# Loop order of the dense units: row chunk outermost, K tiles inside

## The edit

Most units call a new helper `by_chunk`: chunk outside, then K tile, then product. A bank's accumulation is finished before the next bank is begun. Units whose K tiles arrive one by one keep `products` (the first gate of each feed-forward, the first odd unit, the first tiles of the output projections and of the last down), and unit 7 of the odd output projection keeps it too, for its signal after four K tiles. `products` itself also runs its chunks outside now, within one K tile. Callbacks in the middle of a unit count steps of one chunk and one K tile (24 per unit) and stand at the same place in the unit's time. In the output projection the loop is one turn shorter and units 6 and 7 are written out.

```diff
         def products(s, k, nk, wh, wl, xh, xl):
 
-            for n, (w, x) in enumerate(((wh, xh), (wh, xl), (wl, xh))):
-                for c, (a, width) in enumerate(CHUNKS):
+            for c, (a, width) in enumerate(CHUNKS):
+                for n, (w, x) in enumerate(((wh, xh), (wh, xl), (wl, xh))):
                     last = nc.tensor.matmul(PS[:, 3 * s + c, 0:width], w, x[:, a:a + width],
                                             start=(k == 0 and n == 0), stop=(k == nk - 1 and n == 2))
+            return last
+
+        def by_chunk(s, terms, after=None):
+
+            for c, (a, width) in enumerate(CHUNKS):
+                for k, (wh, wl, xh, xl) in enumerate(terms):
+                    for n, (w, x) in enumerate(((wh, xh), (wh, xl), (wl, xh))):
+                        last = nc.tensor.matmul(PS[:, 3 * s + c, 0:width], w, x[:, a:a + width],
+                                                start=(k == 0 and n == 0), stop=(k == len(terms) - 1 and n == 2))
+                    if after:
+                        after(c * len(terms) + k)
             return last
...
             def even_unit(u):
...
-                for k in range(KT):
-                    last = products(s, k, KT, whi[:, s, k, :], wlo[:, s, k, :], xn0[0][:, k, :], xn0[1][:, k, :])
-                    if after:
-                        after(k)
-                last.then_inc(S("in_mm"), 1)
+                by_chunk(s, [(whi[:, s, k, :], wlo[:, s, k, :], xn0[0][:, k, :], xn0[1][:, k, :]) for k in range(KT)],
+                         after).then_inc(S("in_mm"), 1)
...
+                def later_unit(u, s):
+                    reached(pe, l, f"{t}_lo", u + 1)
+                    pe.wait_ge(S("fin_h"), c0 + u - 1)
+                    rows = [n for n in range(HK)] if l == 1 else []
+                    terms = [(whi[:, s, (n + HK * l) % KT, :], wlo[:, s, (n + HK * l) % KT, :], x[0][:, k, :], x[1][:, k, :])
+                             for n, k in enumerate(rows + o["ks"])]
+                    by_chunk(s, terms).then_inc(S(f"{t}_mm"), 1)
...
-                with pe.Fori(1, 4) as j:
+                with pe.Fori(1, 3) as j:
                     for s in range(2):
-                        unit(2 * j + s, s, whi, wlo, c0 + 2 * j + s - 1)
+                        later_unit(2 * j + s, s)
+                later_unit(6, 0)
+                if l == 0:
+                    later_unit(7, 1)
+                else:
+                    unit(7, 1, whi, wlo, c0 + 6)
...
                 def up(s, ps, count, after=None):
 
                     reached(pe, l, f"{t}_uplo", count)
-                    for k in range(KT):
-                        last = products(ps, k, KT, b.uphi[:, s, k, :], b.uplo[:, s, k, :], x[0][:, k, :], x[1][:, k, :])
-                        if after:
-                            after(k)
-                    last.then_inc(S(f"{t}_upmm"), 1)
+                    by_chunk(ps, [(b.uphi[:, s, k, :], b.uplo[:, s, k, :], x[0][:, k, :], x[1][:, k, :]) for k in range(KT)],
+                             after).then_inc(S(f"{t}_upmm"), 1)
...
+                def down_tile(k, ps):
+
+                    c = slice(k * P, (k + 1) * P)
+                    return by_chunk(ps, [(b.dhi[:, n, c], b.dlo[:, n, c], b.hhi[:, n, :], b.hlo[:, n, :]) for n in range(2)])
...
-                        down_products(k, (k + 1) % 2, (0, 1)).then_inc(S(f"{t}_dnmm"), 1)
+                        down_tile(k, (k + 1) % 2).then_inc(S(f"{t}_dnmm"), 1)
...
             def odd_unit(u, s, free, after=None):
                 reached(pe, 1, "in_lo", u + 1)
                 if free is not None:
                     reached(pe, 1, "in_ev", free)
-                for k in range(KT):
-                    if free is None:
-                        pe.wait_ge(S("fin_lo"), 8 + k + 1)
-                    last = products(s, k, KT, whi[:, s, k, :], wlo[:, s, k, :], xn1[0][:, k, :], xn1[1][:, k, :])
-                    if after:
-                        after(k)
-                last.then_inc(S("in_mm"), 1)
+                by_chunk(s, odd_terms(s), after).then_inc(S("in_mm"), 1)
```

More of the change, by code:

```diff
@@ L306, in norm_bcast_after, with after @@
         def norm_bcast_after(pe, n):
-            def after(k):
-                if k == 3:
+            def after(j):
+                if j == 11:
                     norm_pe_bcast(pe, n, 0)
                     norm_pe_bcast(pe, n, 1)
-                if k == 5:
+                if j == 17:
                     norm_pe_bcast(pe, n, 2)
@@ L1057, in ffn_first_hi @@
                 else:
-                    reached(act, 1, "pq_mm", 7)
+                    reached(act, 1, "pq_mm", 2)
                 nc.scalar.copy(b.uphi[:, 0], graw[:, :, 0:P]).then_inc(S(f"{t}_uphi"), 1)
@@ L1970, in first_unit, with last_rows_after @@
                 last.then_inc(S("in_mm"), 1)
-            def last_rows_after(k):
-                for f in FILLS_LAST.get(k, ()):
+            def last_rows_after(j):
+                for f in FILLS_LAST.get(j // 3, ()) if j % 3 == 2 else ():
                     to_rows(f)
@@ L2200, in first_gate, with down_products @@
                     last.then_inc(S(f"{t}_upmm"), 1)
-                def down_products(k, ps, ns):
+                def down_products(k, ps, n):
                     c = slice(k * P, (k + 1) * P)
-                    for n in ns:
-                        last = products(ps, n, 2, b.dhi[:, n, c], b.dlo[:, n, c], b.hhi[:, n, :], b.hlo[:, n, :])
-                    return last
+                    return products(ps, n, 2, b.dhi[:, n, c], b.dlo[:, n, c], b.hhi[:, n, :], b.hlo[:, n, :])
+                def down_tile(k, ps):
+                    c = slice(k * P, (k + 1) * P)
+                    return by_chunk(ps, [(b.dhi[:, n, c], b.dlo[:, n, c], b.hhi[:, n, :], b.hlo[:, n, :]) for n in range(2)])
                 def down(i):
@@ L2227, in down_last @@
                         reached(pe, l, f"{t}_{'gv'[k]}ext", 2 * NB)
-                        down_products(k, k, (0,))
+                        down_products(k, k, 0)
                     reached(pe, l, f"{t}_hlo", 2 * NB)
                     for k in range(2):
-                        down_products(k, k, (1,)).then_inc(S(f"{t}_dnmm"), 1)
+                        down_products(k, k, 1).then_inc(S(f"{t}_dnmm"), 1)
                     for k in range(2, KT):
                         pe.wait_ge(S("fin_h"), 8 * f["n"] + k - 1)
-                        down_products(k, k % 2, (0, 1)).then_inc(S(f"{t}_dnmm"), 1)
+                        down_tile(k, k % 2).then_inc(S(f"{t}_dnmm"), 1)
                 def edges_to_rows():
@@ L2342, in _, with odd_terms, first_odd_unit @@
             ffn(FFN[0])
+            def odd_terms(s):
+                return [(whi[:, s, k, :], wlo[:, s, k, :], xn1[0][:, k, :], xn1[1][:, k, :]) for k in range(KT)]
+            def first_odd_unit():
+                reached(pe, 1, "in_lo", 1)
+                for k, (wh, wl, xh, xl) in enumerate(odd_terms(0)):
+                    pe.wait_ge(S("fin_lo"), 8 + k + 1)
+                    last = products(0, k, KT, wh, wl, xh, xl)
+                last.then_inc(S("in_mm"), 1)
             def odd_unit(u, s, free, after=None):
@@ L2348, in odd_unit @@
                     reached(pe, 1, "in_ev", free)
-                for k in range(KT):
-                    if free is None:
-                        pe.wait_ge(S("fin_lo"), 8 + k + 1)
-                    last = products(s, k, KT, whi[:, s, k, :], wlo[:, s, k, :], xn1[0][:, k, :], xn1[1][:, k, :])
-                    if after:
-                        after(k)
-                last.then_inc(S("in_mm"), 1)
+                by_chunk(s, odd_terms(s), after).then_inc(S("in_mm"), 1)
             pe.wait_ge(S("fin_h"), 15)
-            odd_unit(0, 0, None)
+            first_odd_unit()
             norm_pe_stats(pe, 2)
@@ L2482, in late_products, with early_scores @@
                         nc.tensor.matmul(PS[:, c, 0:width], wt[:, 0, n, :], y, start=(n == 0 and m == 0), stop=False)
-            def early_scores(k):
-                if k == 2:
+            def early_scores(j):
+                if j == 8:
                     pe.wait_ge(S("oi_kds"), 1)
```

## What the kernel has to compute

```python
h = rmsnorm(x, g)                       # (rows, 1024)
z = h @ w_in                            # 2048 columns in layer 0, 1280 in layer 1
x = x + mixer(z) @ w_out                # (1024, 1024)
up = rmsnorm(x, g2) @ w_up              # (1024, 5632): gate and value
c = conv_b + sum(ext[:, j:j + S] * conv_w[j] for j in range(3))   # ext = history of 2 rows, then up
gate, val = split(c, 2)
x = x + (silu(gate) * val) @ w_down     # (2816, 1024)
```

## The kernel as it stood

| what | value |
|---|---|
| time, median of 3 (lowest to highest) | 2424.42 us (2423.51 to 2424.62) |
| the profiled execution: time, span | 2423.64 us, 2421.8 us |
| TensorE matmul busy, count | 2366.1 us (98%), 15001 |
| TensorE weight load busy, count | 2287.4 us (94%), 15001 |
| VectorE, ScalarE, GpSimd busy | 1375.6 us, 805.1 us, 218.1 us |
| chain that ended last: TensorE, of which line 241 | 93%, 80% of the span |
| mean granted TensorE clock | 0.993 |

### One profiled run, no edit

The page is one execution under the profiler, slowest core; times in us unless marked ns, Lnnn a source line. Parts: engine busy times, 40 slices in busy tenths (PEclk is TensorE's granted clock), DMA queues, the critical chain, the costliest instruction groups (busy, mean ns, idle before and its releaser), DMA issues.

```text
span 2421.8 us, 36427 instructions
## 1 busy us (share of the span) xinstructions
PE 2366.1 (98%) x15001; PEld 2287.4 (94%) x15001; DVE 1375.6 (57%) x1943; ACT 805.1 (33%) x1432; POOL 218.1 (9%) x145
## 2 busy tenths in 40 slices
PE   8998898999999999999999999999999999999998
PEld 7998676999999999999999977999999999999997
DVE  4444666655555555555565677446555555555557
ACT  5333566432222222222235587222222222222224
POOL 3445001000000000000012044000000000000003
PEclk9999899999999999999999999999999999999999
DMA  5112100211111111111102110121111111101102
GB/s 157 54 50 76 34 14 10 70 53 53 52 35 44 42 35 52 52 42 44 35 1 66 30 30 2 53 70 53 52 35 52 52 35 49 38 35 52 52 1 76
DMA packets 108802, 111.13 MB, mean 46 GB/s; under 512 B 3448, under 2 KB 98719, under 8 KB 108716
## 3 DMA queue, kind: packets, MB, share of 16 engines
q1 hardware_dynamic: 103780, 107.47, 14.0%
q10 hardware_dynamic: 4936, 2.47, 0.4%
HBM read 99.98 MB, written 9.42 MB: 45 GB/s over the span
## 4 chain that ended last, share of the span: by engine, by line
PE 93%; DVE 3%; ACT 2%; issue 1%; POOL 1%; POOLq 0%; ACTq 0%; DVEq 0%
PE PS L241 80%; PE PS L376 2%; PE PS L2047 2%; PE PS L2469 1%; PE PS L2081 1%; PE PS L2406 1%; PE PS L2065 1%; PE PS L2300 1%; PE PS L2425 1%; PE PS L2249 1%; PE PS L1968 1%; PE PS L2501 0%; PE PS L1950 0%; PE PS L303 0%; DVE nm L1463 0%
## 5 line engine op out<-in xcount | busy, mean ns | idle before, releaser
L241 PE MATMUL PS<-xhi,uphi_f 128*128 128x384 f32 x2064 | 456.2, 329 | 0.5 <-issue 0.5
L241 PE MATMUL PS<-xhi,uplo_f 128*128 128x384 f32 x2064 | 454.9, 328 | 0.0
L241 PE MATMUL PS<-xlo,uphi_f 128*128 128x384 f32 x2064 | 454.9, 328 | 0.0
L241 PEld LDWEIGHTS PS<-xhi,uphi_f 128*128 128x128 f32 x2064 | 352.5, 188 | 1.6 <-issue 0.7
L241 PEld LDWEIGHTS PS<-xhi,uplo_f 128*128 128x128 f32 x2064 | 352.6, 188 | 0.0
L241 PEld LDWEIGHTS PS<-xlo,uphi_f 128*128 128x128 f32 x2064 | 352.5, 188 | 0.0
L1670 DVE TENSOR_TENSOR resid<-PS,resid 128x768 f32<-128x768 f32 x320 | 216.8, 719 | 181.8 <-PE PS L241 181.8
L241 PE MATMUL PS<-hhi_f,dhi_f 128*128 128x384 f32 (+1 forms) x1008 | 223.1, 329 | 2.6 <-DVE hlo_f L1341 2.6
L241 PE MATMUL PS<-hhi_f,dlo_f 128*128 128x384 f32 (+1 forms) x1008 | 222.6, 329 | 0.0
L241 PE MATMUL PS<-hlo_f,dhi_f 128*128 128x384 f32 (+1 forms) x1008 | 222.6, 329 | 0.0
L1076 ACT COPY edge<-ext_f 128x4 f32 (+1 forms) x86 | 17.1, 198 | 530.3 <-DVE ext_f L1596 530.3
(11 more groups left out here) (335 smaller groups left out, 3330.8 us busy)
## 6 DMA issues: line engine op xcount, KB each, us to landing
graw<-in_w_up SPq DMA_DIRECT2D x22, 1024.0 KB, 5.1
vraw<-in_w_up SPq DMA_DIRECT2D x22, 1024.0 KB, 5.0
draw<-in_w_down SPq DMA_DIRECT2D x22, 1024.0 KB, 4.9
wraw<-in_w_in_even SPq DMA_DIRECT2D x16, 512.0 KB, 3.8
wraw<-in_w_in_odd SPq DMA_DIRECT2D x10, 512.0 KB, 4.2
out_y_prompt<-yN SPq DMA_DIRECT2D x8, 512.0 KB, 3.8
xnat<-in_x_prompt SPq DMA_DIRECT2D x3, 1024.0 KB, 6.1
op_raws<-in_w_out_odd SPq DMA_DIRECT2D x12, 256.0 KB, 3.1
```

Source lines behind the costliest of these rows:

```text
L241: last = nc.tensor.matmul(PS[:, 3 * s + c, 0:width], w, x[:, a:a + width], start=(k == 0 and n == 0), stop=(k == nk - 1 and n == 2))
```

## A guess before measuring

The prediction took TensorE's matmul start interval as the bound. 156.5 units at 0.17 us each made 26.6 us, taken as 26 us off, giving 2398 us, range 2391 to 2408 us.

## On the chip

Run time went down by 0.61%.

The changed kernel takes 2410.86 us (median of 5, 2408.48 to 2413.16) against 2424.42 us (median of 5, 2422.88 to 2429.12). The ratio is 0.9939, 95% interval 0.9928 to 0.9951: a gain of 13.6 us, by the interval 11.9 to 17.5 us.

The account below looks back on a forecast made before the run.

Parts of the forecast that it names:

- TensorE's cadence is the bound, and only the order matters: First feed-forward, 600 to 1000 us: TensorE matmuls fill 400.00 of 400 us, one every 166.5 ns; counts stay, only order moves.
- The waits stay where they were: At the end of each unit the waits and the signal keep their place, so no buffer comes free later.
- The old order pays a price at each change of bank: In old-order units, each change of bank seems to have a small price, 2.4 ns per matmul.
- 0.17 us saved per unit of 72 matmuls: Last value unit of each feed-forward: 11.83 us against 12.00 for the old-order unit before; applied to 156.5 units, 26.6 us.
- no bubble shows where this unit changes chunk: In the last value unit, already in the new order, no gap was seen at a change of chunk.
- A down tile saves a quarter of a unit: Down tiles: 166 of 168 change, each counted as a quarter of a unit, 41.5 units at 0.17 us.
- a little less: Down tiles change bank every six matmuls, so may give less; the total was lowered from 26.6 to 26 us.
- The projections save as the up units do: Input and output projections: 31 of 33 units change, each saving 0.17 us like an up unit.
- 26 us forecast: Whole kernel: 84 up, 41.5 down-tile and 31 projection units at 0.17 us make 26.6 us, taken as 26.
- The rival, a pipeline refilled at each chunk start: At 852 chunk starts, 0.167 us each, 142 us more; 2540 us with the 26.6 us saved; chance of slower 0.02.

## Looking back

### Why the direction was right and the size too large

The main cause of the 13.6 us: a TensorE that runs without a pause starts a 384-column matmul every 173.3 ns and a 320-column one every 146.7 ns as long as the width stays, and pays extra where the width changes. The old order ran 384, 384, 320 in turn and paid 6.7 ns in each of the 24 rounds of a unit, 12.00 us per unit where steady intervals make 11.84; the new order changes width once per unit and back, 20 ns, 11.86 us. Two kernels show that it is the width. The old order left as it was, but with three chunks of 384 columns (64 of the columns made twice), ran at 173.3 ns throughout (49.92 us for four units of 72). The new kernel with its two 384-column banks filled in turn, a change of bank at each matmul, kept every interval of the new order, and took 2410.4 us.

- **TensorE's cadence is the bound, and only the order matters: right.** Both kernels keep TensorE busy through 400 of 400 us in the first feed-forward, with 2402 and 2425 matmuls in them, 166.5 and 164.9 ns each; no wait was gained or lost there.

- **The waits stay where they were: nearly.** Ahead of the first down tile of each layer a pause of 0.4 us stands that the kernel before did not have; it delays the next start by 0.57 us, 1.1 us in both layers. The waits for weights that VectorE prepares grew from 0.2 to 1.0 us in the projections, where TensorE now arrives earlier.

- **The old order pays a price at each change of bank: wrong.** It was read off from one unit that already ran in the new order, where bank and width change together. With two equal banks in turn the intervals stayed at 173 ns.

- **0.17 us saved per unit of 72 matmuls: this is the step that failed first.** It came from the one unit of the kernel before that already had the new order, timed at 11.83 us from its first start to the first start behind it. That unit followed an old-order one and so began without the slow intervals that a return from 320 to 384 brings; the return it caused itself fell into the work behind it and was not counted. The trace of before had it in its second instance, right behind the last value unit of layer 1 (timeline: start us, length us, engine, line, operation, shape, count):

```profile
2373.68 0.31 PE L2300 MATMUL PS<-xlo,uphi_f 128*128 128x320 f32 x1
2373.83 0.31 PE L2300 MATMUL PS<-xhi,uplo_f 128*128 128x320 f32 x1
2373.97 0.34 PE L2249 MATMUL PS<-hhi_f,dhi_f 128*128 128x384 f32 x1
2374.15 0.34 PE L2249 MATMUL PS<-hlo_f,dhi_f 128*128 128x384 f32 x1
2374.32 0.35 PE L2249 MATMUL PS<-hhi_f,dlo_f 128*128 128x384 f32 x1
2374.51 0.34 PE L2249 MATMUL PS<-hhi_f,dhi_f 128*128 128x384 f32 x1
2374.69 0.34 PE L2249 MATMUL PS<-hlo_f,dhi_f 128*128 128x384 f32 x1
2374.87 0.33 PE L2249 MATMUL PS<-hhi_f,dlo_f 128*128 128x384 f32 x1
```

  Five intervals take 0.90 us where five of 173.3 ns are 0.87. The forecast's reading that no bubble shows where this unit changes chunk held for 384 to 320 only. Measured in the changed kernel, a unit of 72 takes 11.86 us and saves 0.14: the 84 up units are worth 11.8 us in place of 14.3.

- **A down tile saves a quarter of a unit: the largest miss.** It was weighed by its matmuls (18 of 72), and "a little less" took off 0.6 us in all. But what is left to pay is a sum per unit of work, not per matmul: a tile has six rounds to save (40 ns) and pays the same 20 ns for its own change and return. It went from 3.000 to 2.980 us, 0.020 and not 0.0425: 166 x 0.020 = 3.3 us in place of 7.1. Reversing the chunk order in every second unit, which halves the returns, gave back 10 ns per unit and per tile and moved the slow intervals away from the units' starts; the kernel took 2405.6 us.

- **The projections save as the up units do: too much.** The even and odd input projections and the odd output projection, 28 units, saved 1.4, 0.5 and 0.7 us in the trace: 2.6 us, where 28 x 0.17 would be 4.8. In the even input projection most units saved 0.12 to 0.16 us, as the up units do; what is missing in the others went mostly into longer waits for VectorE, at one unit for its weights (0.53 us in place of 0.19), at another for a tile that it transposes (0.7 in place of 0.4).

- **The sum: 26 us forecast, 13.6 measured.** At the prices of the loops the up units and down tiles are worth 11.8 + 3.3 = 15.1 us; the two feed-forwards show 12.2. Of the difference, 1.1 us are the new pauses ahead of the first down tiles and 1.6 us a stretch of half clock (1.2 GHz) at the start of the second feed-forward, which the profiled execution of the changed kernel had and that of the kernel before had not: some 12 matmuls at 1608 us started 0.32 and not 0.173 us apart. All stages that changed show some 15 us, and between 16 and 17 without that half clock. This lies within the measured 11.9 to 17.5; the forecast's 26 us does not, and 2410.86 us lies 2.9 us above its range of 2391 to 2408. No part of the shortfall has to be put on the clock: in other runs both kernels had mean granted clocks of 0.990 to 0.992, and the profile of the old order with three equal widths has a half clock at the start of the second feed-forward too. At the end of the profiled execution the clock fell twice more, and the last down tiles of layer 1 took 3.1 us longer than before. The pause ahead of them was 2.21 us in both kernels; why the clock fell in one and not in the other was not settled.

- **The rival, a pipeline refilled at each chunk start (142 us more): not borne out**, but it had the grain that the sum lacked, a price per run of matmuls. It measured 20 ns per unit or tile, not 167 ns per chunk.

### What to carry to other kernels

Where TensorE is the bound, give consecutive matmuls the same number of columns: equal chunks, or all matmuls of one width first, and neighbouring units in mirrored order so that they meet at the same width. Whether they go to one PSUM bank or to several in turn made no difference here. When a piece of the kernel that already has the new form serves as the measure, time it in the company it will have after the change, from steady state to steady state, and ask of each saving whether it goes by the matmul or by the unit.

### What the hardware showed that was not expected

The price of a change of width is not one number: 6.7 ns for a round of 384, 384, 320, 2.2 ns for a round of 384, 320, and 20 ns for one change and return between long runs. In the last case the change to 320 gives 8 ns back (145, 140, then 147) and the return costs 28 ns over five intervals (175, 177, 185, 176, 182, then 173). What in the engine does this was not found.

Steady fp32r intervals were 173.3 ns at 384 columns and 146.7 ns at 320: the 64 columns between them take 26.7 ns, one column per cycle at 2.4 GHz. That makes 160.0 and 133.3 ns for the columns, and leaves 13.3 ns more at either width. The Trainium skill's page "TensorE: Matmul & The Clock Gate", section "Back-to-back issue gap", gives N / 2.4 + 2.5 ns for a lone matmul at full clock, 162.5 and 135.8 ns here as an estimate by that page; the trace differs by 10.8 ns, with a weight load before each matmul.

At half clock the 13.3 ns are gone: the 384-column matmuls near 1608 us in the changed kernel started every 320 ns, as 384 columns at 1.2 GHz take. The same page and section of the Trainium skill give N / 1.2 for half clock, and the trace agrees with 320 ns. The timeline of the changed kernel there (start us, length us, engine, line, operation, shape, count):

```profile
1608.73 0.52 PE L250 MATMUL PS<-xhi,uplo_f 128*128 128x384 f32 x1
1609.05 0.52 PE L250 MATMUL PS<-xhi,uphi_f 128*128 128x384 f32 x1
1609.37 0.52 PE L250 MATMUL PS<-xlo,uphi_f 128*128 128x384 f32 x1
```
